# A projected piece in one run of 24 matmuls at its second place in the filling, instead of two runs of 12 at two places

## The diff under test

Both halves of a piece are put where the second half stood. The unit where the first half stood stays in the list, without a matmul; it still carries the loads and splits of weights and the other engines' steps that were put there. The number of units, of places and of matmuls is the same.

```diff
@@ half_pieces(tiles, d)
         for tc in range(PIECES):
             p = first_piece(t) + tc
-            units[n].append(("project", (p, 0), d))
-            units[n + 1] += [("project", (p, 1), d), ("piece", p, d)]
+            units[n + 1] += [("project", (p, 0), d), ("project", (p, 1), d), ("piece", p, d)]
             n += 2
```

## The program it belongs to

```python
u = rmsnorm(h, norm_w[layer])
proj = jnp.einsum('bld,de->ble', u, w_in[layer])          # 1040 x 1024 by 1024 x 7184
(q, k, v, g_attn, c_b, c_c, c_h, g_conv, z, xbc, dt) = jnp.split(proj, IN_SPLIT_POINTS, axis=-1)
y_attn = diff_attention_branch(q, k, v, attn_lambda[layer], attn_norm_w[layer], layer) * jax.nn.silu(g_attn)
y_conv = short_conv_branch(c_b, c_c, c_h, sconv_w[layer]) * jax.nn.silu(g_conv)
y_ssm = ssd_branch(z, xbc, dt, ...)
y = jnp.concatenate([y_attn, y_conv, y_ssm], axis=-1)
h = h + jnp.einsum('bld,ed->bld', y, w_out[layer])
```

```python
p = jax.nn.softmax(jnp.where(mask, s, MASK_VALUE), axis=-1)
a = p[:, :, 0] - lam * p[:, :, 1]
return jnp.einsum('bhqk,bkhe->bqhe', a.astype(v.dtype), v)
```

## Baseline

| | |
|---|---|
| time, median of 3 runs | 1175.62 us (1174.39 to 1178.89) |
| span of the profiled execution | 1170.8 us |
| PE busy | 1107.4 us (95%), 6761 matmuls |
| weight load (PEld) busy | 1007.4 us (86%) |
| DVE busy | 618.7 us (53%) |
| ACT busy | 371.0 us (32%) |
| POOL busy | 293.1 us (25%) |
| DMA, mean | 73 GB/s |
| granted PE clock | 9 or more tenths of full speed in all 40 slices |

### One profiled run, no edit

One profiled execution on the slowest core, in us unless ns is written; L12 is line 12 of the kernel. 1 busy time (PEld: TensorE's weight loads), 2 busy tenths in 40 slices (PEclk: granted clock), 3 DMA queues, 4 the chain that ended last, 5 costly groups with the idle time before them and its releaser, 6 DMA issues.

```text
span 1170.8 us, 18755 instructions
## 1 busy us (share of the span) xinstructions
PE 1107.4 (95%) x6761; PEld 1007.4 (86%) x6761; DVE 618.7 (53%) x1269; ACT 371.0 (32%) x816; POOL 293.1 (25%) x255
## 2 busy tenths in 40 slices
PE   4999999999999999999999999999999998999997
PEld 3799888999998789999887899998888997888886
DVE  6344675556246756561477565615776546225324
ACT  5213332223233322232332222333332324333324
POOL 5312121233211212322112133321211332432433
PEclk9999999999999999999999999999999999999999
DMA  5111011310210113103101121031012222863423
GB/s 186 37 39 38 18 37 37 89 50 26 93 54 18 37 44 84 54 20 105 42 18 37 55 73 54 19 115 30 19 36 64 71 81 81 345 224 124 154 81 144
DMA packets 91875, 85.88 MB, mean 73 GB/s; under 512 B 4478, under 2 KB 78316, under 8 KB 91788
## 3 DMA queue, kind: packets, MB, share of 16 engines
q1 hardware_dynamic: 91788, 84.70, 22.9%
HBM read 72.03 MB, written 12.66 MB: 72 GB/s over the span
## 4 chain that ended last, share of the span: by engine, by line
PE 48%; issue 33%; POOL 7%; DVE 6%; DMA 2%; ACT 2%; SPq 1%; POOLq 0%; DVEq 0%; ACTq 0%
PE ps L1326 22%; PE ps L1333 15%; POOL w_lo L725 5%; PE ps L1486 3%; PE ps L1318 2%; POOL small L712 2%; DMA acum_b<-acum_scratch 2%; PE ps L1500 2%; PE ps L1435 1%; DVE lm_buf L1204 1%; PE ps L1502 1%; DVE work L1132 1%; PE ps L1506 1%; ACT w_hi L794 1%; PE ps L1455 1%
## 5 line engine op out<-in xcount | busy, mean ns | idle before, releaser
L1326 PE MATMUL ps<-u_hi,w_hi 128*128 128x348 f32 x1152 | 389.8, 338 | 8.2 <-ACT conv_u L848 4.3
L1326 PE MATMUL ps<-u_lo,w_hi 128*128 128x348 f32 x1152 | 371.4, 322 | 0.0
L1326 PE MATMUL ps<-u_hi,w_lo 128*128 128x348 f32 x1152 | 371.2, 322 | 0.0
L1326 PEld LDWEIGHTS ps<-u_hi,w_hi 128*128 128x128 f32 x1152 | 218.6, 190 | 15.7 <-issue 5.4
L1326 PEld LDWEIGHTS ps<-u_lo,w_hi 128*128 128x128 f32 x1152 | 218.1, 189 | 0.8
L1326 PEld LDWEIGHTS ps<-u_hi,w_lo 128*128 128x128 f32 x1152 | 217.6, 189 | 0.0
L725 POOL TENSOR_TENSOR w_lo<-w_raw,w_hi 128x1024 fp32r<-128x1024 f32 (+1 forms) x56 | 129.2, 2307 | 190.3 <-ACT w_hi L794 190.3
L712 POOL TENSOR_TENSOR small<-small,m_half 128x1 f32<-128x1 f32 (+1 forms) x81 | 54.5, 672 | 458.4 <-DVE small L1179 308.9
L1333 PE MATMUL ps<-w_hi,u_hi 128*128 128x512 f32 x256 | 99.8, 390 | 4.1 <-DVE u_lo L977 3.3
L1333 PE MATMUL ps<-w_hi,u_lo 128*128 128x512 f32 x256 | 101.6, 397 | 0.0
L1333 PE MATMUL ps<-w_lo,u_hi 128*128 128x512 f32 x256 | 101.4, 396 | 0.0
(11 more groups left out here) (198 smaller groups left out, 1661.1 us busy)
## 6 DMA issues: line engine op xcount, KB each, us to landing
w_raw<-in_w_in SPq DMA_DIRECT2D x56, 512.0 KB, 3.8
work<-y_scratch SPq DMA_DIRECT2D x32, 512.0 KB, 3.6
acum_b<-acum_scratch SPq DMA_DIRECT2D x32, 256.0 KB, 4.1
w_raw<-in_w_out SPq DMA_DIRECT2D x32, 256.0 KB, 4.2
work<-in_x SPq DMA_DIRECT2D x8, 512.0 KB, 3.7
y_scratch<-ys SPq DMA_DIRECT2D x8, 512.0 KB, 3.2
work<-in_x SPq DMA_DIRECT2D x4, 1024.0 KB, 8.7
out<-work SPq DMA_DIRECT2D x8, 512.0 KB, 2.7
```

Of the source, the lines that this page charges most:

```text
L1326: ins = eng.matmul(dst, w[:, k, 0:m], u[:, k, cols], start=(k == 0 and n == 0), stop=(k == KD - 1 and n == 2))
```

## Expected

PE was taken as the bound, busy 95% of the span; lost cover of 5.3 + 4.6 + 2.6 less 1.2 gave 11.3 us a head, less 3, about 33 us over four heads: 1208 us, 8 in 10 between 1188 and 1226.

## Measured

Run time went up by 5.0%.

The changed kernel took 1231.41 us (median, 1228.28 to 1236.38) against 1175.01 us before: some 56 us slower. The ratio on record is 1.0498, interval 1.0475 to 1.0521, which makes it 58 us. The direction was as forecast, and the size was far above it. Lines of the kernel after are one lower than before: L1325 is the projection, L1434 the scores, L1317 the transposes, L1184 the gating, L876 the exponential.

What follows compares the result with a forecast made beforehand.

Steps and rivals of the forecast that it cites:

- the nine places: Attention stage, per head: places that lose their half and leave PE waiting, priced in three kinds at 5.3, 4.6 and 2.6 us.
- between transposes and second scores: Blocks 1, 3, 4, 7: the exponential stands bare; 1.9 us in block 7, 0.9 to 1.3 for narrower blocks, together 5.3 us.
- between first scores and transposes: Blocks 2, 5, 6: gating by DVE ends the wait; block 6 loses 1.9 us, the others 1.2 and 1.5, together 4.6.
- ahead of the next block's scores: Blocks 0 and 2, before the next block's first scores: waits of 1.1 and 1.5 us, together 2.6 us a head.
- the scan stage: Its middle place holds two or three units, so it should stay as it was.
- block 4's wait saved: Attention stage, block 4: a whole piece ahead of its transposes saves its wait, some 1.2 us a head.
- 3 us a head taken off: Each head: DVE catches up during stalls, shortening the next wait, and later pieces find bank and weights ready; 3 us less.

## Review

### Why the prediction had the direction right and the size wrong

**The main cause.** The forecast was 33 us, to 1208 us, 8 in 10 between 1188 and 1226; measured were 56 us, to 1231.4. The change leaves matmuls out of every second place of the filling, and at nine places of a head's attention stage nothing else covers a chain of DVE and ACT that PE then waits for. Those waits add 11.9 us a head (13.7 at the nine places after, 1.78 there before, in the second head), 47.6 us over four heads; over the whole execution the waits for the gated block, the exponential and an attention block's output grew by 47.0 us. And PE's idling lets its granted clock fall, 6 to 8 us more. Together that is 54 to 56 of the 56 us. Moving only those nine pieces took 1232.6 us against 1231.4 for the whole change. With the change everywhere but at those nine places the kernel took 1181.5 us, against 1172.8 for the kernel before beside it.

**Right: what bounds, and where the cover goes.** The prediction named PE as the bound, named the nine places from the weights of the filling, and priced each by what the neighbouring engine still had to do. By kinds of place, in us a head, as forecast and as measured: between transposes and second scores 5.3 and 4.94; between first scores and transposes 4.6 and 4.05 (0.90, 1.26 and 1.89 more at block 6); ahead of the next block's scores 2.6 and 2.96 (1.36, 0.43 and 1.17). The sum, 12.5 against 11.95, is right to 5%; single places were off by up to 0.3 us, and part of that cancels.

**Right: the scan stage.** It was said to stay as it was, since its middle places hold two or three units. The time went up by 58.5 us in the attention stages and by 61.2 us over the span, and moving the nine pieces of the attention stage alone, with the scan as before, cost as much as the whole change.

**Wrong: block 4's wait saved.** A whole piece now stands ahead of block 4's transposes, and the forecast took 1.2 us off for it. The wait was 1.17 us and is 1.13 us. The timeline of the second head shows why. Before the change, the piece's drain by ACT (L856), the DVE work behind it (L1130 and L1132, the taps of a convolution), the scores (L1435), their row maximum (L1153) and the transposes (L1318):

```profile
356.15 0.45 ACT L856 COPY work<-ps 128x348 f32<-128x348 f32 x1 [1.03 <-PE ps L1326]
...
356.99 0.82 DVE L1130 TENSOR_SCALAR work<-work,par_cw,par_cb 128x1044 f32<-128x1044 f32 x1
...
357.84 3.29 DVE L1132 SCALAR_TENSOR_TENSOR work<-work,par_cw 128x1044 f32<-128x1044 f32 x1
357.86 1.24 PE L1435 MATMUL ps<-work 128*128 128x512 f32 x4
...
361.32 0.84 DVE L1153 TENSOR_REDUCE small<-ps 128x1 f32<-128x656 f32 x1 [0.19 <-DVE work L1132]
...
362.57 0.74 PE L1318 MATMUL ps<-ident,work 128*128 128x128 f32 x5 [1.17 <-DVE work L1185]
```

After it (each line one lower):

```profile
375.38 1.24 PE L1434 MATMUL ps<-work 128*128 128x512 f32 x4
375.58 0.45 ACT L855 COPY work<-ps 128x348 f32<-128x348 f32 x1 [2.97 <-PE ps L1325]
...
376.15 0.82 DVE L1129 TENSOR_SCALAR work<-work,par_cw,par_cb 128x1044 f32<-128x1044 f32 x1 [1.59 <-ACT work L855]
...
377.01 3.53 DVE L1131 SCALAR_TENSOR_TENSOR work<-work,par_cw 128x1044 f32<-128x1044 f32 x1
...
380.73 0.84 DVE L1152 TENSOR_REDUCE small<-ps 128x1 f32<-128x656 f32 x1 [0.19 <-DVE work L1131]
...
381.98 0.74 PE L1317 MATMUL ps<-ident,work 128*128 128x128 f32 x5 [1.13 <-DVE work L1184]
```

Before, the piece ended one half ahead of the scores, and its drain began 1.7 us before them. Now it ends right at the scores, the drain begins 0.2 us behind them, and DVE waits 1.59 us for it. DVE takes its steps in the order of the list, the taps ahead of the row maximum, so the maximum starts 5.35 us behind the scores instead of 3.46. The chain grew by 1.9 us, as much as the cover.

**Wrong: 3 us a head taken off.** The forecast let DVE catch up during each stall and shorten the next wait, and let later pieces find banks and weights ready. With the half put back ahead of block 6's transposes alone (1217.4 us), that wait fell by 1.9 us and the exponential's waits kept their 6.7 us a head, so nothing was paid back from this wait to the ones behind it. The waits for a piece's drain did go, but they were 4.3 us in all, about 1 us a head, and they lay in the scan stage; with them back, in the run that moves only the nine pieces, the time was 1232.6 us against 1231.4, no difference that can be told. So of the 3 us a head the runs show at most this 1.

**Wrong: no term for PE's clock.** The forecast priced idle time at its length only. In the first head after the change, in stretches of 1 us (PE's busy time first after the length; the granted clock third from the end), and the transposes of block 6 (L1317) at the end of the wait:

```profile
163.00:164.00 1.00, 0.00 (x0) 0.00 (x0) 0.81 (x2) 0.00 (x0) 0.00 (x0) 1.00 1.09 318
164.00:165.00 1.00, 0.00 (x0) 0.00 (x0) 1.00 (x1) 0.00 (x0) 0.00 (x0) 0.91 0.42 125
165.00:166.00 1.00, 0.50 (x3) 0.53 (x4) 1.00 (x3) 0.00 (x0) 0.00 (x0) 0.50 0.00 0
...
168.00:169.00 1.00, 1.00 (x7) 1.00 (x6) 0.00 (x0) 1.00 (x3) 0.00 (x0) 0.88 0.04 8
```

```profile
165.50 1.73 PE L1317 MATMUL ps<-ident,work 128*128 128x128 f32 x7 [3.70 <-DVE work L1184]
```

PE sits idle ahead of block 6's transposes, the clock falls from 1.00 to 0.50 (from 2.4 to 1.2 GHz) within that wait, and PE then starts its work at half clock: the seven transposes take 1.73 us, against 0.95 before the change. In all four heads the clock falls in this wait. In the third head the stage's granted clock is 0.92, against 0.98 in the second with the same waits, and it is 5.5 us longer (107.9 against 102.4). There the clock also falls earlier, in a wait of only 1.14 us at block 4, and the scores behind that wait take 2.50 us instead of 1.35; the same waits left it up in the second head, and no run shows why. That idling does it was shown by keeping PE busy: with useless matmuls in the emptied places, 10.8 us of them in a head, the third head's stage had a clock of 0.98 and 102.4 us, the other three 1.00, and the kernel took 1223.0 us against 1231.4.

The Trainium skill, in "TensorE: Matmul & The Clock Gate", Part 1 on the clock gate, under "What's actually happening", says that "the default state is throttled, and activity releases the throttle". The runs agree: added activity alone, the useless matmuls, raised the granted clock from 0.981 to 0.996.

The three terms close the gap: 8.3 us a head were forecast (12.5 less 1.2 less 3); measured were 11.9 of waits and 1.5 to 2 of clock, 54 to 56 us over four heads.

### What to carry to other kernels

In a list of steps that every engine walks in order, filler work is worth what stands at each place, not what it sums to: find for every pair of dependent steps the chain that runs between them on the other engines, and see that at least that much independent work lies there. Two halves at two places covered two chains; one whole piece covers one, and also ends later, so what waits for its drain starts later (here by 1.9 us at one place, as much as the cover that it gave). When such waits return on the bounding engine, don't count on one to shorten the next without a row that shows it, and look at the granted clock as well.

### What the runs showed of the hardware that was not expected

Idle time of a few microseconds cost PE more than its own length. With one wait of 3.67 us a head cut to 1.8, by the half put back ahead of it, 12 to 15 us came back over four heads, of which the wait itself is 7.6. And useless matmuls, added where the matmul engine would have idled, raised its granted clock from 0.981 to 0.996 and made the kernel 6 to 8 us faster, although that engine is its bound.
